# Row width and split of the first modulation sums in a transformer block with expert lookup

### Which function is being tuned?

```python
mod = jax.nn.silu(c) @ ada_w[l] + ada_b[l]          # (1, 1024) @ (1024, 6144)
sh1, sc1, g1, sh2, sc2, g2 = jnp.split(mod[:, None, :], 6, axis=-1)
h = rmsnorm(x, norm1_g[l]) * (1.0 + sc1) + sh1      # x is (1, 256, 1024), float32
proj = h @ w_in[l]                                  # (1024, 3072)
...
x = x + g1 * y
h2 = rmsnorm(x, norm2_g[l]) * (1.0 + sc2) + sh2
```

### Which lines change?

Each of the two vectors is now loaded as one matrix of 1024 columns: the first of its two places holds input blocks 0 to 3, the second blocks 4 to 7, in rows of 4 KB, and each place in two DMAs of two blocks. VectorE sums 1024 columns at a time over the eight blocks; the last block is done in two instructions of 512 columns, each of which raises the new semaphore `first_summed`, on which TensorE waits. `ada_summed`, which releases the places, is raised after the fourth block and at the end. The small copy stands behind block 5.

```diff
@@ block.sync
                 occupant[place] = job
-                src, k = chunk_dram(w, 0, a, a + 512), 0
                 if job[0] == "ada" and job[1] < 4:
-                    k = KD // 2
-                    sp.dma_start(slot512(place)[:, 0:k, :], src[:, 0:k, :]).then_inc(first_half_landed[job[1]], 16)
-                sp.dma_start(slot512(place)[:, k:, :], src[:, k:, :]).then_inc(w_landed[place], 16)
+                    first = 512 * ADA[job[1] // 2 * 2]
+                    src, k = chunk_dram(w, 0, first, first + 1024), 4 * (job[1] % 2)
+                    sp.dma_start(slot1024(place)[:, 0:2, :], src[:, k:k + 2, :]).then_inc(first_half_landed[job[1]], 16)
+                    sp.dma_start(slot1024(place)[:, 2:4, :], src[:, k + 2:k + 4, :]).then_inc(w_landed[place], 16)
+                else:
+                    sp.dma_start(slot512(place), chunk_dram(w, 0, a, a + 512)).then_inc(w_landed[place], 16)
@@ block.tensor
             def first_columns(i):
-                pe.wait_ge(ada_summed, i + 1)
+                pe.wait_ge(first_summed, i + 1)
...
-                pe.wait_ge(ada_summed, 3)
+                pe.wait_ge(first_summed, 3)
                 turned(("shift", 0), first_sums[:, 2, :])
...
-                        pe.wait_ge(ada_summed, 4)
+                        pe.wait_ge(first_summed, 4)
                         turned(("shift", 1), first_sums[:, 3, :])
@@ block.vector
-            def first_sum(i, steps):
-
-                w, acc = slot512(W1_PLACE[("ada", i)]), first_sums[:, i, :]
+            def first_sum(pair, steps):
+
+
+                acc = first_sums[:, 2 * pair:2 * pair + 2, :].rearrange("p a b -> p (a b)")
                 for k in steps:
+                    i = 2 * pair + k // 4
+                    row = slot1024(W1_PLACE[("ada", i)])[:, k % 4, :]
+                    if k % 4 == 0:
+                        dve.wait_ge(first_half_landed[i], 16)
+                    elif k % 4 == 2:
+                        weights1(dve, ("ada", i))
                     if k == 0:
-                        dve.wait_ge(first_half_landed[i], 16)
-                        ins = dve.tensor_scalar(acc, w[:, k, :], csil[:, k:k + 1], None, ALU.mult)
+                        chain.step(dve.tensor_scalar(acc, row, csil[:, k:k + 1], None, ALU.mult))
+                        continue
+                    chain.wait()
+                    if k < KD - 1:
+                        chain.step(dve.scalar_tensor_tensor(acc, row, csil[:, k:k + 1], acc, ALU.mult, ALU.add))
+                        if k == 3:
+                            chain.wait()
+                            dve.sem_inc(ada_summed, 1)
                     else:
-                        if k == KD // 2:
-                            weights1(dve, ("ada", i))
-                        chain.wait()
-                        ins = dve.scalar_tensor_tensor(acc, w[:, k, :], csil[:, k:k + 1], acc, ALU.mult, ALU.add)
-                    if k < KD - 1:
-                        chain.step(ins)
-                    else:
-                        ins.then_inc(ada_summed, 1)
+                        for half in range(2):
+                            a = slice(512 * half, 512 * half + 512)
+                            dve.scalar_tensor_tensor(acc[:, a], row[:, a], csil[:, k:k + 1], acc[:, a], ALU.mult, ALU.add)\
+                                .then_inc(first_summed, 1)
+                        dve.wait_ge(first_summed, 2 * pair + 2)
+                        dve.sem_inc(ada_summed, 1)
...
             dve.wait_ge(silu_ready, 1)
-            first_sum(0, range(KD))
-            first_sum(1, range(KD // 2))
+            first_sum(0, range(6))
             small_columns()
-            first_sum(1, range(KD // 2, KD))
+            first_sum(0, range(6, KD))
...
             for k in range(KD):
                 dve.tensor_scalar(hT[:, k, :], hT[:, k, :], gain1[:, k:k + 1], None, ALU.mult).then_inc(hT_scaled, 1)
-            for i in (2, 3):
-                first_sum(i, range(KD))
+            first_sum(1, range(KD))
```

More of the change, by code:

```diff
@@ L710, in program @@
         ada_summed = sem("ada_summed")
+        first_summed = sem("first_summed")
         ang_ready = sem("ang_ready")
@@ L803, in slot512, with slot1024 @@
             return wring[:, n, :].rearrange("p (k m) -> p k m", k=KD)
+        def slot1024(n):
+            return wring[:, n, :].rearrange("p (k m) -> p k m", k=4)
         def weights1(pe, job):
```

### What did one profiled run look like?

How to read it: one execution, slowest core, us unless ns; L and a number is a source line. 1 busy time by engine, 2 the same in 40 slices (tenths; PEclk the granted TensorE clock), 3 DMA queues, 4 the chain that set the end, 5 groups by cost and what they waited for, 6 DMA issues and landing times.

```text
span 1109.1 us, 11296 instructions
## 1 busy us (share of the span) xinstructions
PE 981.3 (88%) x3307; PEld 532.2 (48%) x3307; DVE 657.3 (59%) x1549; ACT 326.3 (29%) x818; POOL 523.6 (47%) x578
## 2 busy tenths in 40 slices
PE   3999999999998787787869989889798998699998
PEld 3858655864543332333324534434353443355654
DVE  5957776986764764865675576467445554332142
ACT  4113232222221211111153635312254440144162
POOL 1310011667777777777656645656564572100000
PEclk9999999999999789788899999999899998899999
DMA  9998855999999999999999999999999998984760
GB/s 339 325 389 321 314 195 175 379 370 407 409 409 410 412 413 411 412 414 409 398 412 409 410 407 406 401 411 398 412 410 407 409 400 314 339 323 140 274 228 19
DMA packets 142040, 394.90 MB, mean 356 GB/s; under 512 B 16744, under 2 KB 23456, under 8 KB 141856
## 3 DMA queue, kind: packets, MB, share of 16 engines
q0 software_dynamic: 75392, 274.86, 62.9%
q1 hardware_dynamic: 64224, 118.61, 29.5%
q10 hardware_dynamic: 2368, 0.76, 0.3%
HBM read 393.15 MB, written 1.05 MB: 355 GB/s over the span
## 4 chain that ended last, share of the span: by engine, by line
PE 54%; DMA 25%; POOL 8%; issue 6%; DVE 4%; ACT 2%; SPq 0%; POOLq 0%; DVEq 0%; ACTq 0%
PE bank L1780 18%; DMA wring<-in_peer_u,ids 15%; PE bank L1828 12%; PE bank L1511 8%; POOL wring L999 5%; DMA wring<-in_peer_v,ids 4%; DMA wring<-in_ada_w 3%; PE bank L1588 3%; PE bank L1852 2%; DMA R<-in_w_in 2%; PE bank L1501 1%; POOL R L999 1%; POOL modb L999 1%; DVE wring L2395 1%; DMA pT<-in_w_gla_gate_up 1%
## 5 line engine op out<-in xcount | busy, mean ns | idle before, releaser
L2395 DVE CUSTOM_DVE_ANT_0 wring<-wring,bank 128x1024 f32<-128x1024 f32 x224 | 273.3, 1220 | 223.2 <-DMA wring<-in_peer_u,ids 218.8
L999 POOL DMA_INDIRECT wring<-in_peer_v,ids x224 | 213.6, 954 | 154.6 <-PE bank L1780 69.8
L1780 PE MATMUL bank<-wring,R 128*128 128x512 f32 x496 | 243.4, 638 | 36.6 <-ACT R L1267 33.2
L999 POOL DMA_INDIRECT wring<-in_peer_u,ids x224 | 213.7, 954 | 76.1 <-issue 55.9
L1780 PE MATMUL bank<-wring,modb 128*128 128x512 f32 x384 | 183.3, 616 | 26.6 <-DMA wring<-in_peer_v,ids 16.2
L1780 PEld LDWEIGHTS bank<-wring,R 128*128 128x128 f32 x496 | 98.7, 205 | 161.8 <-issue 140.4
L1780 PEld LDWEIGHTS bank<-wring,modb 128*128 128x128 f32 x384 | 70.9, 194 | 117.5 <-issue 84.4
L1052 POOL TENSOR_SCALAR small<-small 128x1 f32<-128x1 f32 (+3 forms) x13 | 2.5, 192 | 215.1 <-ACTq L1348 121.3
L1828 PE MATMUL bank<-R,hT 128*128 128x512 f32 (+1 forms) x192 | 92.1, 607 | 6.4 <-DMA R<-in_w_in 6.4
L1828 PE MATMUL bank<-wring,hT 128*128 128x512 f32 (+1 forms) x192 | 83.6, 587 | 0.0
L1260 ACT ACTIVATE small<-small 128x8 f32<-128x8 f32 x32 | 6.7, 208 | 230.6 <-DVE small L2395 230.6
(11 more groups left out here) (386 smaller groups left out, 1248.1 us busy)
## 6 DMA issues: line engine op xcount, KB each, us to landing
wring<-in_w_in SPq DMA_DIRECT2D x14, 2048.0 KB, 15.3
wring<-in_ada_w SPq DMA_DIRECT2D x8, 2048.0 KB, 14.0
R<-in_w_in SPq DMA_DIRECT2D x8, 2048.0 KB, 19.1
wring<-in_w_out SPq DMA_DIRECT2D x6, 2048.0 KB, 10.9
wring<-in_ada_w SPq DMA_DIRECT2D x8, 1024.0 KB, 15.3
R<-in_w_out SPq DMA_DIRECT2D x4, 2048.0 KB, 19.8
wring<-in_peer_wq SPq DMA_DIRECT2D x2, 2048.0 KB, 10.7
wring<-in_peer_u,ids POOLq DMA_INDIRECT x224, 12.4
```

Of the source, the lines that this page charges most:

```text
L999: pool.indirect_dma_start(dst, None, table, bass.IndirectOffsetOnAxis(index, 0)).then_inc(landed, 16)
L1780: last = pe.matmul(pb[half][:, :], diag[b][:, s, :], v_place(n, b, s)[:, half * 512:(half + 1) * 512], start=False, stop=last_row, skip_gr ...
L2395: dve.tensor_tensor_reduce(row, row, h_psum(t), 1.0, 0.0, ALU.mult, ALU.add, a8[:, b, s:s + 1]).then_inc(u_free, 1)
```

### How fast was the old version?

| what | value |
|---|---|
| median of 3 runs | 1111.0 us |
| the profiled execution: its own time, its span | 1111.05 us, 1109.1 us |
| busy in the span: PE, DVE, ACT, POOL | 88%, 59%, 29%, 47% |
| granted TensorE clock, mean of the span | 0.955 |
| chain of waits: PE, DMA, POOL, issue, DVE | 54%, 25%, 8%, 6%, 4% |
| DVE, first block of a chunk (L2049), 128x512 | 0.48 us |
| DMA rate from 24 to 37 us | 387 GB/s |
| first 48 products of L1511 (from 24.55 us), and the next 48 (from 42.21 us) | 12.66 us, 10.60 us |

### What was expected?

The prediction had TensorE waiting for VectorE, and VectorE working behind the DMA. A delay of 2.6 us at 42 us, less 1.3 us absorbed later, gave +1.3 us, 1112.3 us, range 1109.6 to 1115.0.

### Did it help?

Change in run time: +0.41%.

| | before | after |
|---|---|---|
| median of 9 runs each | 1110.87 us | 1116.06 us (1114.54 to 1119.58) |
| ratio after to before, 95% interval | | 1.0041 (1.0031 to 1.0052) |
| span of the profiled execution | 1109.1 us | 1113.9 us |
| `c` lands, counted from its issue | 8.4 us | 11.5 us |
| first sum starts | 9.40 us | 12.47 us |

The change costs 0.41%, 4.6 us by the ratio, to which the interval belongs; the two medians lie 5.2 us apart. The forecast was +1.3 us with a range that ended at 1115.0 us.

What follows compares the result with a forecast made beforehand.

Steps and rivals of the forecast that it cites:

- A step of 1024 columns takes 1.29 us: VectorE's first sum: one step of 1024 columns takes 1.29 us where two of 512 take 1.56 us.
- The sum starts at 9.4: VectorE's first sum was to start at 9.4 us, the same time as in the kernel before.
- TensorE runs 7.4 us: TensorE's columns and transposes, behind the sum, run 7.4 us from 20.4 us; first product near 28.6, 4 us late.
- Some comes back: TensorE's first 48 products took 12.66 us, the next 48 10.60; transposes may take the slow stretch, ending about 2 us late.
- 1.3 us absorbed: TensorE's 1.27 us wait for VectorE, itself waiting for another vector's weights, was to take up 1.3 us of the delay.
- the second pair's sum: VectorE's sum after the gain, ending near 40.3 us, holds the shift's transposes; TensorE about 2.6 us behind at 42 us.
- its worst case: At TensorE's first products, nothing comes back of the slow stretch: 1114.5 us.

### Why was the prediction wrong?

**The main cause.** The change let TensorE begin only when all eight blocks of both halves of the first vector were summed, and by its row size it delayed the start of that sum. TensorE's sixteen transposes and its first columns, hidden before behind the sum of the second half, now came behind the whole sum: 7.90 us from TensorE's release to the first product instead of 2.90. And the small load of `c`, without which no sum can begin, landed 11.5 us after its issue instead of 8.4. Against these 8.1 us stand 2.4 us by which the sum became shorter. With the transposes put ahead of the columns the kernel took 1113.72 us (0.22% above the kernel before, which had a median of 1111.60 us beside these runs), with rows of 2 KB 1114.21 us (0.23%), with both 1112.57 us (0.10%, interval 0.00 to 0.20), against 0.41% (0.31 to 0.52) for the whole change. Each gives back about 2 us of 4.6, both together 3.4. The last figure is clear of the noise; the intervals of the two single ones touch that of the whole change, so how the loss divides between them is known roughly.

**A step of 1024 columns takes 1.29 us: right.** 1.28 to 1.30 us was measured. The forecast had TensorE released 11.0 us after the sum's start (9.4 to 20.4 us); with rows of 2 KB it was 10.74 us.

**"The sum starts at 9.4": this step failed.** The load of `c` was taken as fixed because the diff does not touch it. It consists of 1024 elements of 4 bytes on ScalarE's queue, and the same DMA engines carry the rows of the weights on SyncE's. The packets show how they share: from 6 to 7 us 166 elements passed beside 165 rows of 2 KB in the kernel before, and 97 beside 95 rows of 4 KB in the changed one. By 5.5 us, while `x` is loaded in both kernels, 581 and 487 packets of that queue had gone; from these counts an estimate for the rest of the 1024 is 443 / 166 = 2.7 us before and 537 / 97 = 5.5 us after, 2.9 us more, where the landing came 3.1 us later. `c` landed after 7.4 us with rows of 1 KB, 8.4 to 8.8 us with 2 KB (four profiles), 10.9 and 11.5 us with 4 KB, and 2.7 us when it was issued ahead of everything on SyncE's queue. The sum started at 12.47 us, 3.07 us late, of which about 0.9 was to be had back, as the wait for the third block's weights fell away. The Trainium skill, "DMA: Bandwidth & Descriptors", section "Queues, rings and completion order", states that each DMA engine takes turns between the queues it has work for and switches only after a whole packet; that the two queues' packet counts go one for one agrees with the turns.

**"TensorE runs 7.4 us" behind the sum: right.** It ran 6.9 us, from 22.31 to 29.19 us. Its release had been forecast for 20.4 us, and these 1.9 us are mostly the late start of the sum less what was had back; so the first product came at 30.21 us where 28.6 was forecast. The kernel before with this order alone took 1112.95 us, 0.14% (0.04 to 0.25) more than without it.

**"Some comes back", about 2 us from a slow stretch that ends sooner: mis-sized.** In the kernel before the first 48 products took 12.66 us and the next 48 took 10.60, so that 2 us of a slower pace could be saved if the transposes took that stretch. In the changed kernel's profile the first 48 took 12.06 us, 0.6 us back and not 2. In the kernel before with the transposes put behind both sums they took 10.60 us, so there the 2 us did come back; other profiles had up to 13.37 us. The term is real, but its size in one execution was not to be known from one profile.

**1.3 us absorbed near 80 us: right.** TensorE's wait of 1.27 us is gone, and the delay goes from 5.06 to 3.72 us.

**The sum of it.** At 42 us a delay of 2.6 us was forecast and 5.06 us measured: the first product came 1.6 us later than forecast, the slow stretch gave back 1.4 us less, and 0.6 us that had been set down for the second pair's sum did not arise (TensorE was 5.07 us late at the end of the 48 products and 5.06 us at the first shifted product). 5.06 less 1.3 gives 3.7 us at 190 us, and not +1.3. The range ended 4 us above the kernel before, its worst case had nothing coming back of the slow stretch, and no case had the sum start late. Between these 3.7 us and the 4.6 us of the ratio something under 1 us stays open. So does the rest of 0.1% with both parts undone, which cannot be told from nothing.

### What carries over to other kernels?

When a DMA's rows are made longer, look at what tiny loads share the engines with it at that moment. A load that the diff never mentions can land later, since each of its elements waits for one row: here 3.1 us for 4 KB. Issued ahead of the bulk, `c` landed after 2.7 us; but `x` and the weights then came later, the first product gained 1.6 us, and the time of 1115.17 us (0.30%) could not be told from the changed kernel's. When two results that came one after the other are made to come together, write down what another engine did between them; the sum became 2.4 us shorter and the lost overlap cost 5.0. Measure a place by several executions where an engine is still changing its pace.

### What did the runs show of the hardware?

The pace of TensorE changes, and the granted clock does not always show it. The changed kernel in stretches of 2 us (us, PE busy and number of products, granted clock, DMA share, GB/s):

```profile
26.00:28.00 2.00, 2.00 (x12) 1.00 1.03 412
28.00:30.00 2.00, 1.18 (x6) 1.00 1.02 408
30.00:32.00 2.00, 1.79 (x4) 1.00 1.02 407
32.00:34.00 2.00, 2.00 (x8) 1.00 1.03 390
34.00:36.00 2.00, 2.00 (x11) 1.00 1.06 389
```

From 30.21 us on these are the same products (a count includes those that reach over an edge). The first four take 1.79 us, 0.45 us each, and at the pace of 48 in 10.60 us one takes 0.22 us; yet the granted clock reads 1.00, the 2.4 GHz level, in every row. TensorE had worked from 22.31 to 29.19 us before. The transposes show the same two paces: four of 128x128 take 0.44 us in the chain of waits of this profile, near 42 us, and sixteen took 3.65 us at 24 us, twice as long for each.

```profile
42.27 0.44 PE bank L1551 x4
```

One of the eight profiles has the slow stretch in the granted clock too, that of the changed kernel with the transposes ahead of the columns. TensorE had worked from 19.27 to 24.91 us and stood still for 1.02 us:

```profile
26.00:27.00 1.00, 1.00 (x5) 0.92 0.99 393
27.00:28.00 1.00, 1.00 (x4) 0.50 1.02 397
28.00:29.00 1.00, 1.00 (x3) 0.50 1.06 414
29.00:30.00 1.00, 1.00 (x4) 0.50 1.03 414
30.00:31.00 1.00, 1.00 (x6) 0.87 1.03 410
31.00:32.00 1.00, 1.00 (x6) 1.00 1.02 410
```

At 0.50, the 1.2 GHz level, 3 to 4 products stand in each us, as in the slow stretches of the other profiles, and 6 at 1.00. So the slow stretch is most likely this lower level in all of them, and its record is missing in seven. The ratio of the two paces is that of the two clocks, 1.2 and 2.4 GHz, of the Trainium skill, "TensorE: Matmul & The Clock Gate", Part 1; its caveats on the gate's trace events say that these have been seen to be unreliable, and the rows above agree. Two kernels with the same order and nearly the same times up to this point, the changed one with 2 KB rows (columns from 20.58 us) and the one with `c` ahead (from 20.72 us), took 13.37 and 11.98 us for the 48 products, so 1.4 us here does not follow from the order of the work.

Rows of 4 KB do move faster. From 22 to 28 us, with all DMA engines busy, the view of DMA shows before and then after:

```profile
DMA packets 1179, 2.32 MB, mean 386 GB/s; under 512 B 48, under 2 KB 48, under 8 KB 1179
```

```profile
DMA packets 652, 2.45 MB, mean 409 GB/s; under 512 B 40, under 2 KB 40, under 8 KB 652
```

That is 6% more, and the changed kernel with rows of 2 KB is back at 386 GB/s. The time shows nothing of it, as neither VectorE's sums nor TensorE's first 48 products wait for weights in the changed kernel.
